# Regrouped second layer, half units at the start and small products for the layer norm between the layers

### What does this kernel compute?

```python
DEPTH, D_MODEL, SEQ, N_HEADS, HEAD_DIM = 2, 1024, 512, 16, 64
GROUPS = ((128, 1), (512, 4), (2048, 16))

def conv_mixer(x, buf, w_in, dw_w, dw_b, ln_g, ln_b, w_out):
    a, gl, z = jnp.split(jnp.einsum('btd,de->bte', x, w_in), 3, axis=-1)
    u_all = jnp.concatenate([buf, a * jax.nn.sigmoid(gl)], axis=1)
    c = depthwise_causal_conv(u_all, dw_w)                  # width 31
    c = layer_norm(c + dw_b, ln_g, ln_b)
    return jnp.einsum('bte,ed->btd', jax.nn.silu(c) * jax.nn.silu(z), w_out), u_all[:, -30:]

def dilated_attn_mixer(x, kv_bufs, p0, w_in, w_out):
    h = jnp.einsum('btd,de->bte', x, w_in)                  # q, k, v of three groups, and z
    # each group: windowed, strided attention on cache and new keys; cache is returned shifted
    o = jnp.einsum('btgh,btghe->bthe', softmax_over_groups(lses), outs)
    return jnp.einsum('bte,ed->btd', o * jax.nn.silu(z), w_out), new_kv

for i in range(DEPTH):                                      # prompt and samples
    y = layer_norm(ALPHA * y + mixer[i](y), norm_g[i], norm_b[i])
```

### What does the change do?

- The second layer's units come in another order (`STREAM`): `v0` and `q0` alternate, z's first half comes in the middle among the `k0` units, z's second half stays last, and banks are assigned by step. The tables of slots are new, and the output units are part of the slot loop (`ALL = SLOTS + 4`).
- At the start, 18 products of the matrix of ones run before any data; units 0 and 1 are loaded and split in halves, x in eight chunks; `vec`, the taps and `res` come later, `ident`, `pick` and `sel` after the convolution.
- Between the layers, the sums for the norm are taken as token columns of two by products with `ones_d[:, 0:2]`, worked on as 128x3 (`tiny`), and spread back over the partitions by products of ones with diagonals; 6 and 14 further products, which nothing reads, run around the second spread.
- Four landing buffers more early units, two key tiles and a mask are asked for before the norm ends; the four cache copies there are gone, and 8 fewer are made in the first layer's gate units, 16 instead of 6 in the second layer's loop.
- The last norm uses `bn_stats` and `bn_aggr` instead of ScalarE sums and squares; norm_g and norm_b are loaded earlier.

```diff
+FILL = (6, 14)
+START_FILL = 18
-STEPS = [("v0", 0), ("v0", 1)] + [(b, h) for b in ("q0", "q1", "q2") for h in (0, 1)]
-for h in (0, 1):
-    STEPS += [("k0", 4 * h + j) for j in range(4)] + [(b, h) for b in ("k1", "k2", "v1", "v2")]
-STEPS += [("z", 0), ("z", 1)]
+STREAM = alternate(whole("v0", 0), whole("q0", 0)) + alternate(whole("v0", 1), whole("q0", 1))
+STREAM += [x for b in ("q1", "q2") for half in (0, 1) for x in whole(b, half)]
+STREAM += alternate([("k0", j, 0) for j in range(4)], whole("z", 0))
+STREAM += [x for b in ("k1", "k2", "v1", "v2") for x in whole(b, 0)]
+STREAM += [("k0", j, 0) for j in range(4, KC)]
+STREAM += [x for b in ("k1", "k2", "v1", "v2", "z") for x in whole(b, 1)]
...
+PRE = 5
-LN_COPIES = 4
-COPY1_AT = {0, 2, 53, 57, 61, 67}
+COPY1_AT = {1, 5, 9, 55, 57, 59, 61, 70, 73, 76, 77, 78, 79, 80, 81, 83}
-HEAD_AT = {r: i for i, r in enumerate((46, 49, 52, 54, 56, 58, 60, 62, 66, 69, 72, 74, 75, 76, 77, 78, 79))}
-OUT_TICK = {5: 0, 9: 1, 13: 2}
+HEAD_AT = {r: i for i, r in enumerate((50, 53, 56, 58, 60, 62, 64, 66, 70, 73, 76, 77, 78, 79, 80, 81, 82, 83))}
+OUT_TICK = {5: 0, 9: 1, 13: 2, 17: 3}
+GB_AT = 76
+OT_AT = {77: 0, 78: 1, 82: 2}
+ALL = SLOTS + 4
...
-            load_unit(0)
-            for h in range(4):
-                sp.dma_start(u_in[:, 2 * h:2 * h + 2, :], d["xu"][:, 2 * h:2 * h + 2, :]).then_inc(x_in[h], 16)
-                if h == 0:
-                    load_unit(1)
+            load_half(0, 0)
+            load_x(0)
+            load_half(1, 0)
+            load_x(1)
+            load_x(2)
+            load_x(3)
+            load_half(0, 1)
+            load_x(4)
+            load_half(1, 1)
+            load_x(5)
+            load_x(6)
+            load_x(7)
...
-            for n in range(U_L1 + LAND, U_L1 + 2 * LAND):
-                load_unit(n)
-            copy_next(LN_COPIES)
+            load_tiles(1)
+            load_unit(U_L1 + LAND)
+            load_tiles(1)
+            load_unit(U_L1 + LAND + 1)
+            sp.dma_start(mask_s[:, :], d["mask_s"]).then_inc(masks_in, 16)
+            load_unit(U_L1 + LAND + 2)
+            load_unit(U_L1 + LAND + 3)
+            load_unit(U_L1 + LAND + 4)
+            load_unit(U_L1 + LAND + 5)
...
+            def stats1():
+                pe.wait_ge(summed, 2 * (KC - 1) - 1)
+                for t, a in enumerate(TOK3):
+                    pe.matmul(B[4][:, 2 * t:2 * t + 2], row_sum[:, a:a + P], ones_d[:, 0:2], start=t == 0, stop=False)
+                pe.wait_ge(res_done, KC)
+                for t, a in enumerate(TOK3):
+                    mm = pe.matmul(B[4][:, 2 * t:2 * t + 2], res[:, KC - 1, a:a + P], ones_d[:, 0:2], start=False, stop=t == 2)
...
+            def spread(x):
+                pe.wait_ge(made, 4)
+                pe.wait_ge(diag_done, x + 1)
+                for t, a in enumerate(TOK3):
+                    mm = pe.matmul(B[6 + x][:, a:a + P], ones[:, :], diag[:, x, t, :], start=True, stop=True)
+            def fill(count):
+                for _ in range(count):
+                    mm = pe.matmul(B[3][:, :], x_hi[:, 0, 0:P], x_hi[:, 1, 0:512], start=True, stop=True)
...
+            pe.wait_ge(made, 1)
+            for _ in range(START_FILL):
+                pe.matmul(B[7][:, 0:P], ones_d[:, :], ones_d[:, :], start=True, stop=True)
...
-            stats(1)
+            stats1()
+            spread(0)
+            fill(FILL[0])
+            spread(1)
+            fill(FILL[1])
...
-            for r in range(SLOTS):
-                project(r)
+            for r in range(ALL):
+                if r < SLOTS:
+                    project(r)
+                else:
+                    project_out(r - SLOTS)
...
-            turn_outputs(0)
-            turn(STEPS[-1])
-            turn_outputs(1)
-            tick(HEADS + 1)
-            turn_outputs(2)
-            project_out(0)
-            project_out(1)
+            project_out(4)
             turn_outputs(3)
-            project_out(2)
-            project_out(3)
+            project_out(5)
+            project_out(6)
+            project_out(7)
...
-            deviation(1)
+            act.wait_ge(var_done, 2)
+            act.activation(tiny[:, 3, :], tiny[:, 2, :], ACT.Sqrt, bias=eps[:, :]).then_inc(std_done, 1)
...
-            inverse(1, 2)
+            dve.tensor_scalar(tiny[:, 0, :], B[4][:, 0:6:2], -1.0, 0.0, ALU.mult, ALU.add).then_inc(tiny_done, 1)
+            dve.tensor_tensor(tiny[:, 1, :], tiny[:, 0, :], tiny[:, 0, :], ALU.mult).then_inc(tiny_done, 1)
+            make_diag(0, 0)
+            dve.tensor_tensor(tiny[:, 2, :], B[5][:, 0:6:2], tiny[:, 1, :], ALU.subtract).then_inc(var_done, 1)
+            move(1, 0)
+            dve.reciprocal(tiny[:, 4, :], tiny[:, 3, :]).then_inc(tiny_done, 1)
+            make_diag(1, 4)
+            move(1, 1)
...
+                dve.bn_stats(ln_part[0:NOS, half, :], r_tok[0:NOS, cols]).then_inc(ln_step, 1)
             dve.wait_ge(ln_step, 2)
+            dve.bn_aggr(ln[0:NOS, 0:2], ln_part[0:NOS, :, :].rearrange("p h s -> p (h s)")).then_inc(ln_step, 1)
```

More of the change, by code:

```diff
@@ L276, in build @@
         B = [bank[i // 2][:, (i % 2) * 512:(i % 2 + 1) * 512] for i in range(8)]
-        x_in = [sem(f"x_in{h}") for h in range(4)]
+        x_in = [sem(f"x_in{k}") for k in range(KC)]
+        w_first = [sem(f"w_first{n}") for n in range(2)]
         xy_in = sem("xy_in")
@@ L396, in out0_bank, with step_banks @@
             return B[(6, 7, 0, 1, 2, 3, 6, 7)[m]]
[L399 to L402, removed]
+        own_banks = {("v0", 0): (0, 1, 2), ("q0", 0): (3,), ("v0", 1): (4, 5, 6), ("q0", 1): (0,), ("z", 0): (6,)}
+        rest = [s for s in STEPS if s not in own_banks]
+        own_banks |= {s: (1 - i % 2,) for i, s in enumerate(rest)}
+        before = {("q0", 1): ("v0", 0), rest[0]: ("v0", 0), rest[1]: ("q0", 1), ("z", 0): ("v0", 1)}
+        before |= {s: rest[i] for i, s in enumerate(rest[2:])}
+        def step_banks(s):
+            return [B[x] for x in own_banks[s]]
         TURNS = [s for s in STEPS if s[0] in ("z", "q0", "q1", "q2", "k1", "k2")]
@@ L570, in _ @@
                     ahead += 1
+                if r == GB_AT:
+                    sp.wait_ge(tile_used, NPIECE)
+                    for i, name in enumerate(("norm_g", "norm_b")):
+                        sp.dma_start(tiles[0:NOS, i, 0:D], d[name].to_broadcast([NOS, D])).then_inc(gb_in, 16)
                 if r in COPY1_AT:
@@ L729, in project @@
             def project(r):
[L731 to L734, removed]
+                n = U_L1 + r
+                b, half, u = STREAM[r]
+                outs = step_banks((b, half))
                 wait_lo(pe, n)
-                if u == 0 and i >= 2:
-                    pe.wait_ge(evac, i - 1)
+                if u == 0 and (b, half) in before:
+                    pe.wait_ge(evac, STEP[before[b, half]] + 1)
                 if b == "k0":
@@ L781, in collect @@
                 if b[0] == "k":
[L782 to L784 removed]
+                    for e in range(2):
+                        new = out[:, 0:4 * NQ].rearrange("p (c e q) -> p c e q", c=2, e=2)[:, :, e, :]
+                        mm = pe.matmul(new, strips[:, i % 2, e * P:(e + 1) * P], sel[:, :, :], start=True, stop=True)
                 else:
@@ L1106, in mid_high, with sample_high @@
                 act.activation(mid_hi[:, ks, 0:NOWN], mid[:, ks, 0:NOWN], ACT.Copy).then_inc(mid_hi_done, 1)
-            for r in range(SLOTS):
+            def sample_high(half):
+                ks = slice(4 * half, 4 * half + 4)
+                act.wait_ge(mids_done, half + 1)
+                act.activation(mid_hi[:, ks, NOWN:NOS], mid[:, ks, NOWN:NOS], ACT.Copy).then_inc(mids_hi_done, 1)
+            for r in range(ALL):
                 if r:
@@ L1174, in lo, with half_lo, first_x @@
                 sub(w_lo[:, n % RING, :], land(n), w_hi[:, n % RING, :]).then_inc(lo_done, 1)
-            lo(0)
-            for h in range(4):
-                ks = slice(2 * h, 2 * h + 2)
-                dve.wait_ge(x_hi_done, h + 1)
-                sub(x_lo[:, ks, 0:SEQ], u_in[:, ks, U_SLOT:U_STATE], x_hi[:, ks, 0:SEQ])
-                sub(x_lo[:, ks, SEQ:NX], u_in[:, ks, U_SAMPLE:NU], x_hi[:, ks, SEQ:NX]).then_inc(x_lo_done, 1)
-                if h == 0:
-                    lo(1)
+            def half_lo(n, half):
+                cols = slice(half * HALF, (half + 1) * HALF)
+                dve.wait_ge(hi_done if half else hi_first, n + 1)
+                sub(w_lo[:, n, cols], landing[:, n, cols], w_hi[:, n, cols]).then_inc(lo_done if half else lo_first, 1)
+            def first_x(k):
+                dve.wait_ge(x_hi_done, k + 1)
+                sub(x_lo[:, k, 0:SEQ], u_in[:, k, U_SLOT:U_STATE], x_hi[:, k, 0:SEQ])
+                sub(x_lo[:, k, SEQ:NX], u_in[:, k, U_SAMPLE:NU], x_hi[:, k, SEQ:NX]).then_inc(x_lo_done, 1)
+            half_lo(0, 0)
+            first_x(0)
+            half_lo(1, 0)
+            first_x(1)
+            first_x(2)
+            first_x(3)
```

(42 more changed lines are left out.)

380 lines of the change are left out of this document (224 added, 156 removed).

### Where does the old version spend its time?

How to read it: one execution, slowest core, us unless ns; L and a number is a source line. 1 busy time by engine, 2 the same in 40 slices (tenths; PEclk the granted TensorE clock), 3 DMA queues, 4 the chain that set the end, 5 groups by cost and what they waited for, 6 DMA issues and landing times.

```text
span 515.5 us, 9045 instructions; the slowest of 8 cores (507.8 to 515.5 us)
## 1 busy us (share of the span) xinstructions
PE 467.2 (91%) x3587; PEld 363.8 (71%) x3587; DVE 363.7 (71%) x699; ACT 202.6 (39%) x270; POOL 2.5 (0%) x11
## 2 busy tenths in 40 slices
PE   1999799989999989939998799999999999999872
PEld 1989589958988989917775469665687756556651
DVE  2589958996896887888437996566646765568734
ACT  4541022202325554447233663326425433334542
POOL 0000000000000000001000000000000000000000
PEclk9999899989999989968999999999999999999977
DMA  8997999999867588562999999599895679994410
GB/s 220 309 300 170 239 257 264 254 228 251 258 224 240 158 255 236 194 189 96 260 290 317 277 331 319 167 334 323 289 287 170 173 235 325 279 341 165 150 30 29
DMA packets 34253, 121.58 MB, mean 236 GB/s; under 512 B 6676, under 2 KB 9364, under 8 KB 31844
## 3 DMA queue, kind: packets, MB, share of 16 engines
q1 hardware_dynamic: 34212, 121.02, 78.9%
HBM read 106.20 MB, written 27.34 MB: 259 GB/s over the span
## 4 chain that ended last, share of the span: by engine, by line
PE 76%; DMA 9%; DVE 8%; ACT 4%; issue 3%; SPq 1%; DVEq 0%; ACTq 0%
PE pair L613 39%; PE pair L621 14%; PE pair L637 6%; DMA landing<-w_units 5%; PE pair L762 4%; DVE w_lo L1166 2%; PE pair L870 2%; PE pair L898 2%; DMA u_rep<-u_in 2%; PE pair L815 1%; DMA u_in<-xu 1%; PE pair L872 1%; PE pair L881 1%; ACT w_hi L998 1%; DVE acc L1217 1%
## 5 line engine op out<-in xcount | busy, mean ns | idle before, releaser
L998 ACT ACTIVATE w_hi<-landing 128x1024 fp32r<-128x1024 f32 x120 | 126.1, 1055 | 114.8 <-PE pair L613 55.8
L1166 DVE TENSOR_TENSOR w_lo<-landing,w_hi 128x1024 fp32r<-128x1024 f32 x120 | 145.0, 1219 | 36.7 <-ACT w_hi L998 36.5
L613 PE MATMUL pair<-w_hi,y_hi 128*128 128x512 f32 (+2 forms) x192 | 82.3, 429 | 13.2 <-DVE y_lo L1166 9.5
L613 PE MATMUL pair<-w_hi,y_lo 128*128 128x512 f32 (+2 forms) x192 | 77.5, 403 | 0.0
L613 PE MATMUL pair<-w_lo,y_hi 128*128 128x512 f32 (+2 forms) x192 | 77.2, 402 | 0.0
L621 PE MATMUL pair<-x_hi,w_hi 128*128 128x260 f32 x256 | 53.2, 289 | 10.9 <-DVE x_lo L1166 10.9
L613 PEld LDWEIGHTS pair<-w_hi,y_hi 128*128 128x128 f32 (+2 forms) x192 | 33.7, 175 | 36.6 <-issue 17.0
L1217 DVE SCALAR_TENSOR_TENSOR acc<-u_in,vec_sb,acc 128x358 f32<-128x358 f32 (+1 forms) x160 | 57.5, 444 | 0.0
L621 PE MATMUL pair<-x_lo,w_hi 128*128 128x260 f32 x256 | 52.1, 285 | 0.0
L621 PE MATMUL pair<-x_hi,w_lo 128*128 128x260 f32 x256 | 52.0, 285 | 0.0
L621 PEld LDWEIGHTS pair<-x_hi,w_hi 128*128 128x128 f32 x256 | 40.1, 191 | 11.9 <-issue 11.7
(11 more groups left out here) (169 smaller groups left out, 610.1 us busy)
## 6 DMA issues: line engine op xcount, KB each, us to landing
landing<-w_units SPq DMA_DIRECT2D x120, 512.0 KB, 6.7
kept<-cache SPq DMA_DIRECT2D x36, 480.0 KB, 10.8
u_rep<-u_in SPq DMA_DIRECT2D x32, 283.0 KB, 10.6
tiles<-k_pieces SPq DMA_DIRECT2D x6, 1024.0 KB, 8.5
tiles<-v_pieces SPq DMA_DIRECT2D x6, 1024.0 KB, 9.1
kept<-cache SPq DMA_DIRECT2D x8, 504.0 KB, 8.6
u_in<-xu SPq DMA_DIRECT2D x4, 580.0 KB, 10.3
res<-xy SPq DMA_DIRECT2D x1, 1536.0 KB, 17.0
```

Of the source, the lines that this page charges most:

```text
L613: mm = pe.matmul(out, *ops, start=first and q == 0, stop=last and q == 2)
L998: act.activation(w_hi[:, n % RING, :], land(n), ACT.Copy).then_inc(hi_done, 1)
L1166: return dve.tensor_tensor(out, x, hi_.bitcast(F32), ALU.subtract)
```

### What were the times without the change?

| | |
|---|---|
| time, median of 3 runs | 514.99 us (512.95 to 521.17) |
| profiled execution | 517.3 us, span 515.5 us on the slowest core (507.8 to 515.5) |
| TensorE products busy | 467.2 us (91%), 3587 instructions |
| VectorE busy | 363.7 us (71%) |
| ScalarE busy | 202.6 us (39%) |
| DMA | 121.58 MB, mean 236 GB/s |
| chain that ended last | PE 76%, DMA 9%, DVE 8%, ACT 4% |
| granted TensorE clock, mean of cores | 0.964 to 0.974 |

### What was predicted before the run?

The prediction took TensorE to bound the kernel nearly everywhere. Its terms, 3 + 2.5 + 2.4 + 3 + 3.3 + 2.2 + 1.5 + 1.5 = 19.4 us, took 515 to about 496 us, range 486 to 506.

### Did it help?

New time over old: 0.9604, so faster.

The kernel after took 495.38 us (median of 4 runs), the kernel before 516.19 us in the same session; the ratio is 0.9604 with a 95% interval of 0.9527 to 0.9682.

The account below looks back on a forecast made before the run.

Parts of the forecast that it names:

- Start, 3 us: Ahead of the first product, TensorE's 10.9 us wait for x shortens with half units and single chunks: 3 us gained.
- Sums and reciprocal of the norm between the layers, 2.5 us: Between the layers, dropping the last sums' adds and the wide reciprocal, with diagonals and their products added, gains 2.5 us.
- Filling products between the layers, 2.4 us: At the second layer's first products, granted clock 0.50, filler products should keep the clock: 2.4 us gained.
- Early loads, 3 us: Between the layers, weights and key tiles asked for earlier remove most of the 5.6 us `w_lo` waits: 3 us gained.
- End: 3.3 us idle, 2.2 us clock, 1.5 us of a late `w_lo`: At the end, interleaving heads, turns and output units removes 3.3 us idle; clock gives 2.2, one late `w_lo` wait 1.5.
- Last norm, 1.5 us: The last normalisation loses its 1.25 us squares and a pass for sums, and gains bn_stats: 1.5 us gained.
- The strongest way to miss (509 us): Weight stream paces the second layer, denser late heads wait on VectorE; only start and last normalisation gain: about 509 us.

### Why the total was right and several of its terms were not

The main cause of the gain of 20.4 us (ratio 0.9604; 516.2 to 495.4 us by the medians) is the second layer, with its end and last norm: with only those parts changed, and two small things of the first layer, the kernel took 499.6 us against 514.6 (0.9721), 14.4 us. Between the kernels before and after, the stretch from the second layer's first to its last product shrank on the median core from 275.1 to 259.9 us: 5.2 us less idle time, 5.9 us less lost to the low clock, 3.0 us because 48 tiny products became 20. That each of these counts in full is arithmetic and not a measurement. Start, norm and loads together make the remaining 6 us or so (0.9721 against 0.9604, intervals that just overlap), and putting them back one at a time does not divide it: the start cost nothing, the norm 0.35%, and the cache copies and loads alone, by one run (499.9 us, 0.977), as much as all three, so far as the intervals tell. The total was right, but some of the prediction's terms were not. Point by point, what the prediction of 496 us was made of:

- **Start, 3 us: mis-sized, it is 0.** With whole units, pairs of chunks and no products of ones at the start, the kernel took 494.5 us (0.9613 against 0.9604). The step "I count 3 us of gain" failed in that it took the wait ahead of the first product for time on the path. The first gate did come 2 us earlier, 21.8 against 23.7 us; by the end of the layer the median core stood at 210.8 with the new start and 209.9 with the old one, with 6.0 and 2.1 us of idle time in the layer.
- **Sums and reciprocal of the norm between the layers, 2.5 us: mis-sized, it is about 1.** The gap between the layers was 11.1 us with the old norm and 10.2 with the new one, both without filling. The diagonals and their spreading products, whose wait shows at 1.4 us, replaced much of what they saved.
- **Filling products between the layers, 2.4 us: the clock, yes; the time, no.** The clock loss at the second layer's start went from 2.5 us to 0.0, but without the filling products the kernel took 493.9 us, 0.962 of the kernel before against 0.9604 with them, which one run can't tell apart. What the low clock lost, 2.7 us, was largely given back: the stretch behind it grew by about 1 us, as TensorE then waited 1.0 us less. The step "should keep the clock, 2.4 us" failed in that it took time at the low clock for time of the kernel.
- **Early loads, 3 us: the reason was wrong, the price stays open.** The step was to remove most of 5.6 us of waits for `w_lo`. They were not removed: the core of the page after still waits 4.6 us and 1.8 more, and in the second layer the median core went from 2.9 to 2.0 us. With the loads and copies as before and start and norm old too, the new second layer waited only 0.7 to 2.3 us for `w_lo`; with the new start and norm it waited 4.9 to 7.4 us and the kernel took 499.9 us, about 0.977 of the kernel before on its chip, by one run. There the four cache copies between the layers were issued 0.4 to 3.9 us behind the second layer's first product instead of 4.6 to 7.5 us ahead of it. So beside the new start and norm the new places of loads and copies matter, up to 9 us by that run, and what the early loads are worth by themselves was not measured.
- **End: 3.3 us idle, 2.2 us clock, 1.5 us of a late `w_lo`, 7.0 together: right in size.** In the last 28 us of the products idle time fell from 5.0 to 1.0 us and the clock loss from 3.2 to 0.0 on the median core, 7.2 together. The cause given, "heads, turns and output units interleaved", was half wrong. With four output units moved behind the last heads the kernel took 493.2 and 495.1 us; with the outputs of the first eight heads also turned and split late it took 498.1 us (0.9666 against 0.9597), and every core lost 5.1 to 6.8 us to the clock at the end. So the early turning and splitting of outputs is worth 3.6 us, and the place of the output units nothing that the time shows. The low clock there began 6.0 to 9.8 us ahead of the first output unit, on the core read closely behind a wait of 1.1 us at a late turning, so it was not the wait for the output units' input that brought it.
- **What the end's terms left out: the last weights.** On the two slowest cores of the kernel after, idle time in the last 28 us is 3.6 and 2.8 us, as the last weight unit took 19.7 and 19.0 us to land and the output units' input was split behind it. With the cache copies at their old places, 6 instead of 16 in the second layer, that unit landed in 3.4 to 4.6 us and no core waited over 1.0. These us are still in the 495.4.
- **The clock as a price of its own: shown.** In the kernel before, ten useless products in a wait of 2.83 us gave 4.1 us (511.2 against 515.7 by the medians, ratio 0.9921, 0.9891 to 0.9951); 24 products behind them took 5.82 us where they had taken 7.91, which shows 2.1 us of it. The Trainium skill, "TensorE: Matmul & The Clock Gate", section "What's actually happening", says that the clock has a throttled state of 1.2 GHz, which is the default, and one of 2.4 GHz, which activity releases; by that rule, the trace agrees, with 0.50 and 1.00 as the levels of stretches here and ten products of a head in 1.31 us at the lower and 0.70 at the higher. The same section says that the number of products that run cold varies from run to run; here it is seen from core to core of one run, as the eight cores of the kernel before lost between 1.7 and 4.5 us at the same place of the program.
- **Last norm, 1.5 us: right.** From the last product to the end of the span 9.2 us became 7.7.
- **Not in the sum:** the joined selections and gathers, 3.0 us of TensorE's busy time on one core (3.8 to 2.1 and 1.9 to 0.6).
- **The strongest way to miss (509 us)** was that the weight stream paces the second layer. It did not come to pass. The nearest to it is the one run with old copies and loads and new start and norm, 4.9 to 7.4 us of waits for weights in the second layer (0.977 against 0.9604); even there most of the gain stayed.

So 496 against 495.4 owes something to luck: 5.4 us of terms that brought no time that can be measured (start, clock between the layers) and 1.5 us too much for the norm stood against 3.0 us of small products that were not counted and a gain in waits and clock over the whole second layer larger than the places that were priced.

What stays open: which of the cache copies and the early units matters, as both were put back together and never with the old norm in the otherwise new kernel; how much of the 14.4 us is the order of steps in the loop apart from the end, of which only the late turning and splitting (3.6 us) were undone by themselves; and what the kernel would take with fewer copies beside its last weights.

### What carries over to other kernels?

Where an engine waits a little, again and again, between small products, price the wait and the clock behind it: put a few useless products into the wait and time it, before rebuilding the schedule. Make the inputs of the last stage early, as that was worth 3.6 us here; where its units stood between other work mattered less. Do not put background copies beside the last loads: here the last weights then took up to 19.7 us to land, and the slowest cores waited for them. Compare the cores as well as their median, since the slowest one is the time. And do not price a front wait, or waits for loads, from one core of the slower kernel: ask whether the time is given back by the end of the stage, and when the faster kernel will want its data.

### What was not expected?

- Ten products that nothing reads gave 4.1 us, more than the 3.2 us by which the clock loss of the last 28 us fell, though the interval of 2.5 to 5.6 us holds both.
- The clock fell without a long pause. In 8.60 us with 57 small products, 5.27 us busy, and a longest wait of 2.83 us, it stood at 0.88, and at 0.70 in the 8 us of dense products behind it. With the outputs turned late it fell on one core 1.1 us behind a wait of only 1.1 us.
- The low clock is not always time: 2.7 us of it between the layers cost about 1 us there and nothing that the whole kernel showed, as the products waited less for what they needed.
- A product of 128x8 took 246 ns, one of 128x16 took 242 and one of 128x32 took 269: at these widths the count sets most of the price.
